# Feed-forward weights packed by block in DRAM, and the first feed-forward loads moved into the mixing part

**Trace summary.** The page is one execution under the profiler, slowest core; times in us unless marked ns, Lnnn a source line. Parts: engine busy times, 40 slices in busy tenths (PEclk is TensorE's granted clock), DMA queues, the critical chain, the costliest instruction groups (busy, mean ns, idle before and its releaser), DMA issues. The chain is left out here.

```text
span 1360.4 us, 25012 instructions; the slowest of 8 cores (1336.0 to 1360.4 us)
## 1 busy us (share of the span) xinstructions
PE 1123.0 (83%) x7416; PEld 569.1 (42%) x7416; DVE 678.3 (50%) x1377; ACT 585.6 (43%) x1178; POOL 468.7 (34%) x730
## 2 busy tenths in 40 slices
PE   3879995887885925969696974699999999999996
PEld 1546652443443412434343443344444444444443
DVE  0436553767773321342425253266666666536555
ACT  1457542656665421252524244355555555421111
POOL 2424453877652311281745535222322111000000
PEclk9989997999996967979798896799999999999998
DMA  9995759999733899280825401665665433223331
GB/s 152 149 137 143 161 142 145 117 114 121 97 66 93 169 139 189 39 179 7 159 40 113 85 25 47 71 73 63 77 80 63 48 33 32 78 69 129 107 111 63
DMA packets 190997, 133.44 MB, mean 98 GB/s; under 512 B 108774, under 2 KB 169426, under 8 KB 190802
## 3 DMA queue, kind: packets, MB, share of 16 engines
q0 software_dynamic: 111632, 64.70, 35.9%
q1 hardware_dynamic: 79234, 67.14, 21.2%
HBM read 147.39 MB, written 34.40 MB: 134 GB/s over the span
## 5 line engine op out<-in xcount | busy, mean ns | idle before, releaser
L1575 PE MATMUL psum<-arena 128*128 128x512 bf16 (+1 forms) x1760 | 316.1, 343 | 0.0
L632 PE MATMUL psum<-arena 128*128 128x512 bf16 (+3 forms) x952 | 213.5, 362 | 6.5 <-ACT arena L730 5.2
L1575 PEld LDWEIGHTS psum<-arena 128*128 128x128 bf16 x1760 | 148.5, 98 | 167.5 <-issue 2.4
L1592 PE MATMUL psum<-arena 128*128 128x512 bf16 (+1 forms) x748 | 162.0, 379 | 4.3 <-DVE arena L1672 3.3
L1684 DVE SCALAR_TENSOR_TENSOR arena<-arena 128x512 f32<-128x512 f32 x88 | 66.1, 752 | 127.1 <-ACT arena L1647 116.1
L632 PEld LDWEIGHTS psum<-arena 128*128 128x128 bf16 (+1 forms) x952 | 95.9, 118 | 77.3 <-issue 29.4
L1392 DVE TENSOR_TENSOR arena<-psum,arena 128x512 f32<-128x512 f32 (+1 forms) x80 | 44.3, 593 | 165.4 <-PE psum L1300 112.7
L724 ACT ACTIVATE arena<-psum,arena 128x256 bf16<-128x256 f32 (+1 forms) x320 | 116.6, 458 | 13.8 <-DVE arena L851 13.8
L851 DVE TENSOR_REDUCE arena<-psum 128x2 f32<-128x512 f32 (+1 forms) x160 | 90.3, 606 | 56.0 <-PE psum L682 53.6
L1592 PEld LDWEIGHTS psum<-arena 128*128 128x128 bf16 (+1 forms) x748 | 73.5, 99 | 91.9 <-issue 5.1
L1294 PE MATMUL psum<-arena 128*128 128x512 bf16 (+1 forms) x320 | 71.4, 372 | 40.9 <-PEq L935 33.0
(11 more groups left out here) (195 smaller groups left out, 1579.2 us busy)
## 6 DMA issues: line engine op xcount, KB each, us to landing
arena<-wup POOLq DMA_DIRECT2D x44, 256.0 KB, 5.3
arena<-cb POOLq DMA_DIRECT2D x40, 256.0 KB, 8.2
arena<-xp SPq DMA_DIRECT2D x16, 512.0 KB, 7.3
h_scr<-arena POOLq DMA_DIRECT2D x16, 512.0 KB, 3.5
arena<-h_scr SPq DMA_DIRECT2D x16, 512.0 KB, 5.2
y_p<-arena SPq DMA_DIRECT2D x16, 512.0 KB, 3.5
cb_k<-cb POOLq DMA_DIRECT2D x24, 256.0 KB, 5.9
arena<-cb_k SPq DMA_DIRECT2D x24, 256.0 KB, 4.3
```

The source lines that it names most:

```text
L632: ins = pe.matmul(bank(pc["i"] % 2, pc["n"], 0, 0, pc["ntok"]), pc["x"](kc), pc["W"][:, kc, pc["c0"]:pc["c0"] + pc["n"]], start=(kc == 0), ...
L1575: ins = pe.matmul(bank(2 * (c % 4) + part, TT_), wu[j % 3][:, kc, part * 128:(part + 1) * 128], hTv[:, kc, t0:t0 + TT_], start=(kc == 0), ...
L1592: ins = pe.matmul(bank(b0 + hf, 512, 0, 0, n), gT[:, j, s0:s0 + n], Wd[:, j, hf * 512:(hf + 1) * 512], start=(j == 0), stop=(j == NJ - 1))
```

**Timings so far.**

- time, median of 3 runs: 1362.78 us (1361.65 to 1366.42)
- span of the profiled execution, slowest core: 1360.4 us (cores: 1336.0 to 1360.4)
- TensorE busy over the span: 1123.0 us, 83%
- DMA moved, GpSimd's queue: 64.70 MB in 111632 packets
- loads of `wup`: count, size each, issue to landing: 44, 256 KB, 5.3 us (median)
- loads of `wdn`: count, size each, issue to landing: 11, 512 KB, 7.8 us (median)
- load of `stc`: size, issue to landing: 352 KB, 3.7 us

**Task.**

```python
def _merge(oa, ob, ga, gb, w_br_a, w_br_b, w_o):
    m = jax.nn.sigmoid(ga) * (oa @ w_br_a) + jax.nn.sigmoid(gb) * (ob @ w_br_b)
    return m @ w_o

def _post_layer(x, mix, conv_prev, ln1_g, ln1_b, w_up, conv_w, conv_b, w_down, ln2_g, ln2_b):
    h = _layernorm(ALPHA * x + mix, ln1_g, ln1_b)
    u, v = jnp.split(h @ w_up, 2, axis=-1)          # w_up: 1024 x 5632
    if conv_prev is None:
        conv_prev = jnp.zeros((u.shape[0], CONV_W - 1, D_FF), u.dtype)
    ext = jnp.concatenate([conv_prev.astype(u.dtype), u], axis=1)
    t = u.shape[1]
    a = sum((conv_w[j] * ext[:, j:j + t] for j in range(CONV_W)), conv_b)
    f = (jax.nn.gelu(a, approximate=False) * v) @ w_down   # 2816 x 1024
    return _layernorm(ALPHA * h + f, ln2_g, ln2_b), ext[:, t:]
```

**Patch.**

`wup` and `wdn` get another layout in DRAM, made on the host with the other inputs: each up block is 128 rows of 8 KB, and each pair of down blocks is 128 rows of 8 KB. One DMA then loads an up block where two did. The first two up blocks and the convolution state have places of their own, in the area of the buffers `Vr`, and are issued in `mix_ln1`: the state by SyncE after its last load, the up blocks by GpSimd in the last tile, both behind the wait for the last use of `Vr`. `Wd` lies in two parts for that. The transposes and the matmuls are the same.

```diff
-    ("wo", [D, D]), ("wup", [D, 2 * DFF]), ("wdn", [DFF, D]),
+    ("wo", [D, D]), ("wup", [NJ, 128, 8 * 256]), ("wdn", [NJ // 2, 128, 2 * D]),
...
@@ mix_ln1
+    K.d_stc = K.sem("d_stc")
+    K.d_wu = [K.sem("d_wu%d" % q) for q in range(3)]
+    K.OFF_FV = K.OFF_P - 4 * 4864
+    A.at(K.OFF_FV)
+    K.wu01 = [A.alloc([8, 256], BF16) for _ in range(2)]
+    K.stc_in = A.alloc([1, DFF], F32)
...
             for ti in range(NTI):
                 load(of_tile[ti])
+            sp.wait_ge(p_pv, NS)
+            sp.dma_start(out=K.stc_in[0:32, 0, :], in_=I["stc"][:, :]).then_inc(K.d_stc, 16)
...
+                if ti == 4:
+                    pool.wait_ge(p_pv, NS)
+                    for j in range(2):
+                        pool.dma_start(out=K.wu01[j].rearrange("p a b -> p (a b)"), in_=I["wup"][j]).then_inc(K.d_wu[j], 16)
                 for k_, q in enumerate(of_tile[ti]):
...
@@ ffn
-    Wd = A.alloc([NJ, D], BF16)
-    wu_off = A.off
-    wu = [A.alloc([8, 256], BF16) for _ in range(3)]
+    Wd_a = A.alloc([16, D], BF16)
+    assert A.off <= K.OFF_FV
+    A.at(K.OFF_FV + 2 * 4096)
+    Wd_b = A.alloc([NJ - 16, D], BF16)
+    Wd = [Wd_a[:, j, :] for j in range(16)] + [Wd_b[:, j, :] for j in range(NJ - 16)]
+    wu = K.wu01 + [A.alloc([8, 256], BF16)]
...
-            sp.dma_start(out=stc_in[0:32, 0, :], in_=I["stc"][:, :]).then_inc(d_stc, 16)
             sp.dma_start(out=cw[:, :, :], in_=I["convw"][:, :, :]).then_inc(d_cv, 16)
...
-                pool.dma_start(out=wu[j % 3][:, :, 0:128], in_=wupv[:, :, j * 128:(j + 1) * 128]).then_inc(d_wu[j % 3], 16)
-                pool.dma_start(out=wu[j % 3][:, :, 128:256], in_=wupv[:, :, DFF + j * 128:DFF + (j + 1) * 128]).then_inc(d_wu[j % 3], 16)
-
-            load_w(0)
-            load_w(1)
+                pool.dma_start(out=wu[j % 3].rearrange("p a b -> p (a b)"), in_=I["wup"][j]).then_inc(d_wu[j % 3], 16)
+
...
-                    pool.dma_start(out=Wd[:, q:q + 2, :], in_=wdv[:, q:q + 2, :]).then_inc(d_wd, 16)
+                    dst = Wd_a[:, q:q + 2, :] if q < 16 else Wd_b[:, q - 16:q - 14, :]
+                    pool.dma_start(out=dst.rearrange("p a b -> p (a b)"), in_=I["wdn"][j - 2]).then_inc(d_wd, 16)
```

More of the change, by code:

```diff
@@ L1160, in mix_ln1 @@
     A.at(0)
+    K.d_stc = K.sem("d_stc")
[4 more added lines that the diff above has]
+    K.stc_in = A.alloc([1, DFF], F32)
+    A.at(0)
     hT = A.alloc([8, NT], BF16)
@@ L1433, in ffn @@
     gT = A.alloc([NJ, NT], BF16)
-    wd_off = A.off
-    Wd = A.alloc([NJ, D], BF16)
-    wu_off = A.off
-    wu = [A.alloc([8, 256], BF16) for _ in range(3)]
+    Wd_a = A.alloc([16, D], BF16)
[4 more added lines that the diff above has]
+    wu = K.wu01 + [A.alloc([8, 256], BF16)]
     cw = A.alloc([NJ, 3], F32)
@@ L1441, in ffn @@
     ues = A.alloc([NS, 6], F32)
+    off_a0 = A.off
     a0 = [A.alloc([1, 512], F32) for _ in range(4)]
@@ L1447, in ffn @@
     so_p = A.alloc([1, 128], F32)
-    A.at(wd_off)
-    stc_in = A.alloc([1, DFF], F32)
-    A.at(wu_off)
+    stc_in = K.stc_in
+    A.at(off_a0)
     so_s = A.alloc([1, DFF], F32)
@@ L1461, in ffn @@
     hTv = K.arena_t[:, 0:8 * NT].rearrange("p (a b) -> p a b", b=NT)
-    wupv = I["wup"].rearrange("(kc p) n -> p kc n", p=128)
-    wdv = I["wdn"].rearrange("(j p) n -> p j n", p=128)
     NTI = len(tiles)
@@ L1469, in ffn @@
     NBK = len(blks)
-    d_cv, d_stc, d_so, d_wd = K.sem("d_cv"), K.sem("d_stc"), K.sem("d_so"), K.sem("d_wd")
-    d_wu = [K.sem("d_wu%d" % q) for q in range(3)]
+    d_cv, d_so, d_wd = K.sem("d_cv"), K.sem("d_so"), K.sem("d_wd")
+    d_stc, d_wu = K.d_stc, K.d_wu
     p_st, a_st, p_up = K.sem("p_st"), K.sem("a_st"), K.sem("p_up")
@@ L1564, in _ @@
             for j in range(NJ):
-                pe.wait_ge(d_wu[j % 3], 32 * (j // 3 + 1))
+                pe.wait_ge(d_wu[j % 3], 16 * (j // 3 + 1))
                 for ti, (t0, TT_) in enumerate(tiles):
@@ L1591, in down @@
                     for j in range(NJ):
-                        ins = pe.matmul(bank(b0 + hf, 512, 0, 0, n), gT[:, j, s0:s0 + n], Wd[:, j, hf * 512:(hf + 1) * 512], start=(j == 0), stop=(j == NJ - 1))
+                        ins = pe.matmul(bank(b0 + hf, 512, 0, 0, n), gT[:, j, s0:s0 + n], Wd[j][:, hf * 512:(hf + 1) * 512], start=(j == 0), stop=(j == NJ - 1))
                     ins.then_inc(p_dn, 1)
@@ L1731 @@
     shared.update(cst)
-    shared.update(wbrb=f(w_br_b)[0], wo=f(w_o)[0], wup=f(w_up)[0], wdn=f(w_down)[0], sinkb=np.ascontiguousarray(f(sink_a).reshape(1, 2, 2, 2).transpose(0, 2, 3, 1).reshape(1, 8)),
+    shared.update(wbrb=f(w_br_b)[0], wo=f(w_o)[0], wup=np.ascontiguousarray(f(w_up)[0].reshape(8, 128, 2, NJ, 128).transpose(3, 1, 0, 2, 4)).reshape(NJ, 128, 8 * 256),
+                  wdn=np.ascontiguousarray(f(w_down)[0].reshape(NJ // 2, 2, 128, D).transpose(0, 2, 1, 3)).reshape(NJ // 2, 128, 2 * D), sinkb=np.ascontiguousarray(f(sink_a).reshape(1, 2, 2, 2).transpose(0, 2, 3, 1).reshape(1, 8)),
                   sinkr=np.ascontiguousarray(f(sink_a).reshape(2, 4)[(np.arange(128) // 4) % 2]))
```

**Estimate beforehand.** Bounds: a chain of waits at the mixing/feed-forward seam, then TensorE alone in the up projection. Packing zero, early state load 3.6 of 3.8 us: 1362.8 - 3.6 = 1359.2 us, range 1355.5 to 1362.5 for 8 in 10.

**Effect.** The edit saved 0.57% of the run time.

The changed kernel took 1356.87 us (median) against 1362.78 us before. Two of its seven executions, of 1508 and 1510 us, were in a slower state with a lower granted clock, and the ratios in this text leave such executions out. The ratio is 0.9943, with a 95% interval of 0.9915 to 0.9972: faster by 0.57%, or 7.8 us (3.8 to 11.6). Timed a second time beside other kernels it took 1358.64 us against 1364.83 us, ratio 0.9957 (0.9922 to 0.9992), or 5.9 us (1.1 to 10.6).

What follows compares the result with a forecast made beforehand.

Steps and rivals of the forecast that it cites:

- the forecast side: Whole kernel: within 0.3% of the time before, chance 0.52, against 0.41 for faster and 0.07 for slower.
- the mechanism: Seam between mixing and feed-forward: issuing the state load early takes its flight off TensorE's path, 3.8 us, 3.6 kept.
- this stretch's term: Seam before feed-forward: TensorE's transposes start 3.8 us earlier, at about 856.1 instead of 859.91; 3.6 us kept.
- the 0.2 us held back for the block's opening: Feed-forward opening: only 3.6 of 3.8 us kept, since the block's opening on TensorE is not seen in the trace.
- The weights would be the next wait: Seam: the first up block, issued at 856.54 in halves, would be the next wait unless loaded in the last tile.
- The packing is worth zero: Up projection: packing removes GpSimd issues and small descriptors where nobody waits, as TensorE is busy 40.00 of 40 us; zero gain.
- The way to a slower kernel: Mixing's close: early loads crowd the `h_scr` store's queue, delaying it some 15 us, about 1374 us; called unlikely, slower 0.07.

**Why the prediction was wrong.**

The forecast was 1359.2 us, a gain of 3.6 us, with "within 0.3%" as the likeliest outcome. The kernel became 0.57% faster (1356.87 us against 1362.78; interval of the gain 3.8 to 11.6 us). The time lies in the forecast range of 1355.5 to 1362.5 us, the forecast side does not hold: the mechanism was right, its size was too small. That the time lies in the range is no proof of the size, as 1.7 to 3.6 us of the measured fall are not traced to the mechanism.

- **The main cause of the outcome: TensorE's dead time between the mixing part and the feed-forward part.** Two loads that only the feed-forward part needs were issued when its block opened, so their flight stood between the block's opening and the first matmul. With both issued in the last mixing tile, the stretch from the last mixing transpose to the first up matmul fell from 20.04 to 15.82 us in the mean of the eight cores, and the 497 us behind it kept their length. With early loads and the old layout of the weights the stretch was 16.05 us; with the new layout and late loads it was 19.97 us.
- **The step that failed was the size of this stretch's term.** It was taken from one core, the slowest of the profiled execution, as the time from the issue of the state's load to the first transpose, 859.91 - 856.08 = 3.8 us, of which 3.6 were kept. On that core it came out: its wait fell from 14.96 to 11.48 us, by 3.5, and the 0.2 us held back for the block's opening were right, as TensorE started 0.19 us after SyncE's first issue of the new block. But the other cores had more to gain. The wait for the state fell by 3.8 us in the mean of the eight cores (15.29 to 11.48), and another 0.4 us of the mean were waits for the first up block (2.8 us on core 2, 0.3 on core 6), which the core looked at did not have. So the same two loads cost 4.2 us. That is 0.31% of this kernel, just over the line that the forecast stayed under; that the measured ratio lies clearly beyond the line is more than these 4.2 us explain.
- **What this stretch doesn't hold stays open.** The two timings gave 7.8 and 5.9 us, the stretch 4.2. Both intervals reach down to it (3.8 and 1.1 us), and the mean span of the cores in the second timing fell by 4.3 us. The traces show no other place. Behind the stretch nothing changed: less the time that a granted clock below full speed cost them, the up projection takes 314.2 to 314.3 us and the down projection 165.9 to 166.0 us on every core with complete records, in the kernel before, the changed one and all its variants. Ahead of it the mean end of the mixing part came at 834.0 us before and at 832.6 and 837.6 us in the two profiled executions of the changed kernel, earlier once and later once. Argued, not shown: the rest is scatter of the slowest of eight cores. The mixing part, to which the edit adds only the issue of the early loads, took from 315.4 to 325.1 us over cores and kernels.
- **"The weights would be the next wait" was right, and stronger than said.** With the state alone early the kernel gained nothing (ratio 0.9993, 0.9968 to 1.0018): TensorE started its transposes 4 us sooner and then waited for the up block. With the up blocks alone early it gained nothing that can be measured either (0.9985, 0.9966 to 1.0004): it waited for the state. The first up matmul needs both, the state's flight with the 4.2 us of transposes behind it and the up block's flight, and before the change these two ended close together: on the slowest core the block had landed 0.7 us before the first up matmul started.
- **"The packing is worth zero" holds where it was argued.** In the up stage TensorE does 228 matmuls in 40.00 us with either layout, and the whole up projection takes the same 314.2 to 314.3 us at full clock. The layout alone gave a ratio of 0.9982 (0.9958 to 1.0006). That interval leaves room for a gain of up to 5.7 us, for which the traces show no place; with both loads early, the new layout was ahead of the old one by 1.8 ± 1.2 us in the mean span of the cores, which settles nothing. The packets on GpSimd's queue fell from 111632 to 67632. The Trainium skill, "DMA: Bandwidth & Descriptors", section "Why small descriptors are slow (HBM only)", gives the cost of small pieces as a fixed overhead of each packet; the trace agrees with that as far as the queue's share of the DMA engines goes, 35.9% before and 31.3% with the layout alone, and that share bounded nothing.
- **The way to a slower kernel, early loads holding back the store of h, did not come.** On core 7 the early blocks were issued by 825.9 us and had landed by 833.5 us, and the store was issued at 842.85 us and landed 2.9 us later, as it did before.

Packing two halves into one load lengthened the flight, the time from issue to landing, by little: halves of 256 KB landed 5.3 us after their issue (median on the profiled core of before), whole blocks of 512 KB after 5.1 us with the layout alone and 6.2 us in the changed kernel. Size alone doesn't set it: of the two early blocks of the changed kernel's core 7, issued 0.56 us apart, the first took 6.2 and the second 8.1 us, and the 512 KB loads of the down weights took 8.4 us. In this kernel a flight came off the path only by an earlier issue. The Trainium skill, "DMA: Bandwidth & Descriptors", section "Anatomy of one DMA — SWDGE (gpsimd) path", puts about 2 us of such a load down to a fixed part; the trace agrees in that twice the bytes in one load cost little more, and shows only the total, not how it divides.

**What to carry to other kernels.**

Where one stage closes and the next opens, look for loads that depend on nothing in the closing stage and issue them before the close; a wait of 15 us there may hide only 4 us that a load can give back, the rest being the close itself (here GpSimd's last steps, a store and the opening of the next block, 11.5 us that remain). List all that the first instructions of the new stage wait for and move all of it together, since moving one of two loads whose ways to the next matmul end at about the same time moves only the name of the wait. And read such a stretch on every core: the slowest core need not show every wait that the change takes away.

**What the runs showed of the hardware.**

The up projection's length differs between cores and kernels by up to 2 us though its work doesn't and it waits for nothing. These are the first ten microseconds of it on core 0, first of the changed kernel and then of the one with early loads and the old layout, and each time the rest of the stage (windows; columns: busy time of PE, PEld, DVE, ACT and POOL with instructions, granted clock, DMA share, GB/s):

```profile
849.70:859.70 10.00, 10.00 (x42) 4.29 (x42) 3.24 (x5) 3.40 (x7) 0.38 (x2) 0.87 0.08 16
859.70:1165.00 305.30, 305.30 (x1717) 143.88 (x1716) 192.30 (x320) 169.37 (x321) 42.98 (x180) 1.00 0.30 53
```

```profile
848.00:858.00 10.00, 10.00 (x35) 3.94 (x34) 1.68 (x3) 3.30 (x7) 0.37 (x2) 0.70 0.30 27
858.00:1165.00 307.00, 307.00 (x1726) 144.69 (x1724) 193.88 (x322) 169.38 (x322) 67.33 (x199) 1.00 0.50 52
```

At a mean granted clock of 0.87 TensorE started 42 matmuls in ten microseconds, at 0.70 it started 35; afterwards both ran at 1.00. After the stretch between the mixing and the feed-forward part, in which TensorE stood for some 11.5 us and then did 22 small transposes, the first matmuls run at the lower of the two levels, 1.2 GHz, 427 ns from one to the next where 216 ns follow, and there were 6 of them in one case and 14 in the other: 8 x 0.21 = 1.7 us, beside a difference of 1.6 us between 315.63 and 317.22 us of up projection. Over cores and kernels the number went from 6 to 14 with no wait behind it, so a microsecond or two of a stage's length, after a stretch in which TensorE stood, can be the clock and not the edit. Less what the clock cost in the first ten microseconds (10.00 x 0.13 = 1.3 and 10.00 x 0.30 = 3.0 us), both up projections took 314.3 and 314.2 us. The Trainium skill, "TensorE: Matmul & The Clock Gate", section "Part 1: The HAM clock gate (the "warmup" mystery)", has the array at 1.2 GHz when idle and at 2.4 GHz when busy; the trace agrees, with 427 and 216 ns.

The same shows where the up projection ends and TensorE stands for some 3.3 us. These are core 0 and core 1 of the changed kernel, about the first 16 us of the down projection (windows):

```profile
1168.00:1185.00 17.00, 16.43 (x73) 7.61 (x74) 3.22 (x7) 1.31 (x3) 0.00 (x0) 0.90 0.43 149
```

```profile
1167.00:1184.00 17.00, 16.79 (x83) 8.09 (x84) 2.87 (x5) 1.31 (x3) 0.00 (x0) 1.00 0.36 117
```

Core 0 fell to the lower level for part of this stretch (mean 0.90, so 17.00 x 0.10 = 1.7 us lost) and took 167.72 us for the down projection; core 1 stayed at full clock and took 166.00 us.
